# A decoder layer with two attentions: another order of the first fetches and projections, and eight PSUM banks outside attention

### Which function is being tuned?

```python
h = rmsnorm(x, g_mix)
q_sb, k_sb, v_sb, c_q, c_kv, k_rope = split(h @ w_in)         # 512, 512, 512, 384, 256, 32 columns
o_sb = stick_breaking_attention(q_sb, k_sb, v_sb)             # 8 heads of 64
q = rmsnorm(c_q, g_cq) @ w_uq                                 # 8 heads: 64 plain + 32 rotated
kv = rmsnorm(c_kv, g_ckv) @ w_ukv                             # k_nope, v_mla
q_rope, k_rope = apply_rope(q_rope, cos, sin), apply_rope(k_rope, cos, sin)
o_mla = mla_attention(q_nope, q_rope, k_nope, k_rope, v_mla)  # causal softmax
x = x + concat(rmsnorm(o_sb, g_sb_out), rmsnorm(o_mla, g_mla_out)) @ w_out
u = causal_depthwise_conv(rmsnorm(x, g_ffn) @ w_up, conv_w, conv_b)
x = x + (silu(gate) * val) @ w_down                           # D_FF 2816
return rmsnorm(x, g_final)
```

### What does the change do?

A list of its own for the start, y_first, replaces y_dense(-1). It has the order: rotation table of sequence 0, all four x tiles, norms and transposes, compressed projections (c), k (qk 4 to 7), v, then q (qk 0 to 3) with the whole latent expansion of unit 0 among it; y_dense(0) holds that expansion no more. The first four x tiles go to x1, where the output projection needs them later, and are not fetched again. The second sequence's table is built in the first latent attention. Both position tables are fetched at the head, the weights wait for the second x tile, gains are fetched later, and ScalarE waits for cw only in the first up projection. Outside attention (before the first, after the last) dense work takes all eight banks in turn.

```diff
+    def y_first():
+        mp = y_mp(0)
+        st = [("tab", 0, 0)] + [("xload", 0, i) for i in range(4)]
+        st += [("qn", 0, 0), ("qn", 0, 1), ("norm", 0, 0), ("tr", 0, 0), ("norm", 0, 1), ("qn", 0, 2), ("tr", 0, 1),
+               ("norm", 0, 2), ("qn", 0, 3), ("tr", 0, 2), ("norm", 0, 3), ("c", 0, 0), ("tr", 0, 3), ("c", 0, 1),
+               ("ctr", 0, 0), ("c", 0, 2), ("ctr", 0, 1), ("c", 0, 3), ("ctr", 0, 2), ("qk", 0, 4), ("ctr", 0, 3),
+               ("qk", 0, 5), ("krope", 0, 0), ("qk", 0, 6), ("qk", 0, 7), ("kstore", 0, 0)]
+        st += [("v", 0, i) for i in range(4)] + [("vstore", 0, 0)] + mp[:3]
+        for oc in range(4):
+            st += [("qk", 0, oc)] + mp[3 + 5 * oc:8 + 5 * oc]
+        return st + mp[23:]
...
-        mp = y_mp(u)
+        mp = y_mp(u if u else -1)
...
-    ORDER = y_dense(-1)
+    ORDER = y_first()
+    BEFORE = len(ORDER)
     for u in range(NU):
         ORDER += woven(x_sb(u), y_dense(u))
-        ORDER += woven(x_ml(u), y_up(u - 1) if u >= 1 else [])
+        ORDER += woven(x_ml(u), y_up(u - 1) if u >= 1 else [("tab", 0, 1)])
+    AFTER = len(ORDER)
...
-        bk.use(key, 5 + ny % 3, takers)
+        bank = 5 + ny % 3 if BEFORE <= place < AFTER else ny % 8
+        bk.use(key, bank, takers)
...
+        def x_of(u, i):
+            return xt[i % 2] if u else x1[:, i, :]
...
-            act.wait_ge(k_cw, 16)
...
+                    if u == 0 and i == 0 and half == 0:
+                        act.wait_ge(k_cw, 16)
...
-                    if u == 0:
-                        dve.wait_ge(d_trig, 2 * NSEQ)
+                    if T == 0:
+                        dve.wait_ge(d_trig, 2 * (b + 1))
...
+            pool.wait_ge(l_x1[1], 16)
             weights()
...
+                    if u == 0:
+                        if i == 0:
+                            sp.dma_start(out=invf, in_=invf_d[:, :]).then_inc(k_invf, 16)
+                            for k in range(NSEQ):
+                                sp.dma_start(out=posi[k], in_=pos_d[k, :, :]).then_inc(l_pos[k], 16)
+                        sp.dma_start(out=x1[:, i, :], in_=x_d[b, tb * 128:(tb + 1) * 128, :]).then_inc(l_x1[i], 16)
+                        if i == 0:
+                            sp.dma_start(out=gmix, in_=gmix_d[:, :]).then_inc(k_gmix, 16)
+                        if i == 1:
+                            sp.dma_start(out=cbf, in_=cb_d[:, :]).then_inc(k_cbf, 16)
+                        if i == 3:
+                            sp.dma_start(out=gcb, in_=gc_d[:, :]).then_inc(k_gcb, 16)
+                        continue
-                    if n >= 2:
+                    if n >= 6:
                         sp.wait_ge(d_xn, xn_c.at[("norm", (n - 2) // 4, (n - 2) % 4)])
...
-                elif kind == "xl":
+                elif kind == "xl" and u:
```

More of the change, by code:

```diff
@@ L169, in y_dense @@
                ("norm", n, 1), ("xload", n, 3), ("dn", d, 6), ("qn", n, 2), ("tr", n, 1), ("dn", d, 7), ("qn", n, 3),
-               ("norm", n, 2), ("dn", d, 8), ("tr", n, 2), ("dn", d, 9), ("norm", n, 3), ("tab", n, 0), ("dn", d, 10),
+               ("norm", n, 2), ("dn", d, 8), ("tr", n, 2), ("dn", d, 9), ("norm", n, 3), ("dn", d, 10),
                ("tr", n, 3), ("dn", d, 11), ("dn", d, 12), ("dn", d, 13), ("qe", d, 0), ("c", n, 0), ("dn", d, 14),
@@ L181, in y_dense @@
                ("htr", p, 2), ("hn", p, 3), ("v", n, 2), ("htr", p, 3), ("v", n, 3), ("vstore", n, 0)]
-        return [it for it in st if 0 <= it[1] < NU and (it[0] != "tab" or it[1] == 0)]
+        return [it for it in st if 0 <= it[1] < NU]
+    def y_first():
[9 more added lines that the diff above has]
+        return st + mp[23:]
     def woven(xs, ys):
@@ L237, in build_program @@
     kv_no, kv_end = {}, []
-    ny = 0
+    ny = place = 0
+    early = {}
     def ybank(key, takers=1):
         nonlocal ny
-        bk.use(key, 5 + ny % 3, takers)
+        bank = 5 + ny % 3 if BEFORE <= place < AFTER else ny % 8
+        if place < BEFORE:
+            early[bank] = key
+        bk.use(key, bank, takers)
         ny += 1
@@ L248, in slab @@
         slab_src.append((group, row))
-    for it in ORDER:
+    for place, it in enumerate(ORDER):
         kind, u, i = it[0], it[1], it[2]
@@ L435, in build_program @@
         tmp = gT_flat.bitcast(F32)
-        posi = tmp[:, 0:NB].bitcast(I32)
+        posi = [tmp[:, 16 * i:16 * i + NB].bitcast(I32) for i in range(NSEQ)]
         posf = tmp[:, 64:64 + NB]
@@ L451, in build_program @@
         st_w = [sem("st_w%d" % i) for i in range(WSLOTS)]
-        l_pos = sem("l_pos")
+        l_pos = [sem("l_pos%d" % i) for i in range(NSEQ)]
         l_w = [sem("l_w%d" % i) for i in range(WSLOTS)]
@@ L507, in wait_av, with x_landed @@
                 eng.wait_ge(s, v)
+        def x_of(u, i):
+            return xt[i % 2] if u else x1[:, i, :]
+        def x_landed(eng, u, i):
+            if u:
+                eng.wait_ge(l_xt[i % 2], 16 * (2 * (u - 1) + i // 2 + 1))
+            else:
+                eng.wait_ge(l_x1[i], 16)
         def slots_free(done, nw):
@@ L837, in scalar_program @@
                 elif kind == "tab":
[L838 to L841, removed]
+                    for which, dst in ((0, sin_t[i]), (1, cos_t[i])):
+                        act.wait_ge(d_trv, 2 * i + which + 1)
+                        act.activation(out=dst, in_=rt1, func=AF.Sin).then_inc(d_trig)
                 elif kind == "qn" and on_scalar(kind, u, i):
@@ L846, in scalar_program @@
                         act.wait_ge(d_sg, (u - 2) * NJ)
-                    act.wait_ge(l_xt[n % 2], 16 * (n // 2 + 1))
-                    square(out=junk, in_=xt[n % 2], scale=D ** -0.5, accum_out=stat[:, c:c + 1]).then_inc(d_ms)
+                    x_landed(act, u, i)
+                    square(out=junk, in_=x_of(u, i), scale=D ** -0.5, accum_out=stat[:, c:c + 1]).then_inc(d_ms)
                 elif kind == "norm":
@@ L1015, in vector_program @@
                 elif kind == "tab":
[L1016 to L1031, removed]
@@ new lines, in vector_program @@
+                    if i == 0:
+                        dve.wait_ge(k_invf, 16)
+                    dve.wait_ge(l_pos[i], 16)
+                    own.settle(dve.tensor_copy(posf, posi[i]))
+                    own.settle(mul(ang, invf.unsqueeze(1).to_broadcast([128, NB, 16]), posf.unsqueeze(2).to_broadcast([128, NB, 16])))
+                    for which, shift in ((0, 0.0), (1, 0.25)):
+                        own.settle(dve.tensor_scalar(out=rt0, in0=ang, scalar1=1.0 / TWO_PI, scalar2=shift, op0=ALU.mult, op1=ALU.add))
+                        own.settle(dve.tensor_copy(ki, rt0))
+                        own.settle(dve.tensor_copy(rt0, ki))
+                        if i or which:
+                            dve.wait_ge(d_trig, 2 * i + which)
+                        own.settle(dve.scalar_tensor_tensor(out=rt1, in0=rt0, scalar=-CW1, in1=ang, op0=ALU.mult, op1=ALU.add))
+                        own.settle(dve.scalar_tensor_tensor(out=rt1, in0=rt0, scalar=-CW2, in1=rt1, op0=ALU.mult, op1=ALU.add))
+                        if which == 1:
+                            own.settle(dve.tensor_scalar(out=rt1, in0=rt1, scalar1=math.pi / 2, scalar2=None, op0=ALU.add))
+                        dve.tensor_scalar(out=rt1, in0=rt1, scalar1=PI_SAFE, scalar2=-PI_SAFE, op0=ALU.min, op1=ALU.max).then_inc(d_trv)
@@ L1034, in vector_program @@
                     c = (n % 8) * 4
-                    dve.wait_ge(l_xt[n % 2], 16 * (n // 2 + 1))
-                    square(xn_free(("norm", u, i)), xt[n % 2], D, stat[:, c:c + 1]).then_inc(d_msv)
+                    x_landed(dve, u, i)
+                    square(xn_free(("norm", u, i)), x_of(u, i), D, stat[:, c:c + 1]).then_inc(d_msv)
                 elif kind == "norm":
@@ L1042, in vector_program @@
                     if on_scalar("qn", u, i):
-                        dve.wait_ge(l_xt[n % 2], 16 * (n // 2 + 1))
-                    dve.scalar_tensor_tensor(out=dst, in0=xt[n % 2], scalar=stat[:, c + 2:c + 3], in1=gmix, op0=ALU.mult, op1=ALU.mult).then_inc(d_xn)
+                        x_landed(dve, u, i)
+                    dve.scalar_tensor_tensor(out=dst, in0=x_of(u, i), scalar=stat[:, c + 2:c + 3], in1=gmix, op0=ALU.mult, op1=ALU.mult).then_inc(d_xn)
                 elif kind == "tr" and not on_scalar(kind, u, i):
@@ L1320, in sync_program @@
                     sp.dma_start(out=xt[n % 2], in_=x_d[b, tb * 128:(tb + 1) * 128, :]).then_inc(l_xt[n % 2], 16)
[L1321 to L1336, removed]
                 elif kind == "kstore":
@@ L1339, in sync_program @@
                         is_taken(sp, (u, "qk", oc))
+                    if u == 0:
+                        sp.dma_start(out=gob, in_=go_d[:, :]).then_inc(k_gob, 16)
                     sp.dma_start(out=ksb_d[b, :, :, T * 512:(T + 1) * 512].rearrange("a p c -> p a c"), in_=kst).then_inc(st_k, 16)
@@ L1348, in sync_program @@
                 elif kind == "mstore":
+                    if u == 0:
```

(8 more changed lines are left out.)

### What did one profiled run look like?

How to read it: one execution, slowest core, us unless ns; L and a number is a source line. 1 busy time by engine, 2 the same in 40 slices (tenths; PEclk the granted TensorE clock), 3 DMA queues, 4 the chain that set the end, 5 groups by cost and what they waited for, 6 DMA issues and landing times.

```text
span 2839.1 us, 64388 instructions; the slowest of 8 cores (2808.2 to 2839.1 us)
## 1 busy us (share of the span) xinstructions
PE 2285.4 (80%) x17568; PEld 1397.2 (49%) x17568; DVE 1509.9 (53%) x3230; ACT 1850.2 (65%) x4367; POOL 306.3 (11%) x355
## 2 busy tenths in 40 slices
PE   1667667877889888898878787989889887898677
PEld 1334344445554565544654465546554454546425
DVE  2233335653557645466347734675557534574574
ACT  2365756565767888787555577677767888783432
POOL 1000001310002100022002200120002100021021
PEclk8887889989999999999999999999999999999899
DMA  5623437947434333243444344444334232243433
GB/s 136 148 82 104 101 87 159 203 118 176 131 115 136 108 106 135 85 128 115 130 152 133 106 136 133 149 136 127 130 105 139 75 111 99 79 128 108 147 105 112
DMA packets 121268, 348.80 MB, mean 123 GB/s; under 512 B 12000, under 2 KB 44512, under 8 KB 120928
## 3 DMA queue, kind: packets, MB, share of 16 engines
q1 hardware_dynamic: 114592, 319.65, 35.5%
q0 software_dynamic: 6336, 25.04, 5.5%
HBM read 308.92 MB, written 60.75 MB: 130 GB/s over the span
## 4 chain that ended last, share of the span: by engine, by line
PE 52%; DVE 12%; issue 12%; ACT 10%; DMA 10%; POOL 2%; ACTq 1%; DVEq 1%; SPq 0%; POOLq 0%
PE pb L748 12%; PE pb L758 11%; PE pb L737 4%; PE pb L693 3%; PE pb L633 3%; PE pb L586 3%; DVE arena L1183 3%; DVE arena L1184 2%; PE pb L601 2%; POOL arena L1252 2%; PE pb L604 2%; DMA b_up<-arena 2%; DVE arena L966 2%; PE pb L653 2%; DMA arena<-x 2%
## 5 line engine op out<-in xcount | busy, mean ns | idle before, releaser
L748 PE MATMUL pb<-arena 128*128 128x512 bf16 x2816 | 676.3, 384 | 50.4 <-DVE arena L1184 47.6
L966 DVE TENSOR_TENSOR arena<-arena 128x512 bf16<-128x512 bf16 (+8 forms) x1298 | 341.0, 281 | 175.4 <-ACT arena L890 65.1
L748 PEld LDWEIGHTS pb<-arena 128*128 128x128 bf16 x2816 | 257.7, 98 | 357.2 <-issue 99.8
L932 ACT ACTIVATE arena<-pb,arena 128x512 f32<-128x512 f32 x352 | 275.7, 783 | 233.5 <-POOL arena L1252 220.7
L808 ACT ACTIVATE arena<-pb 128x512 f32<-128x512 f32 (+3 forms) x640 | 345.0, 539 | 102.0 <-PE pb L589 67.0
L817 ACT ACTIVATE arena<-pb 128x512 bf16<-128x512 f32 (+3 forms) x640 | 346.7, 542 | 90.2 <-PE pb L617 87.4
L836 ACT ACTIVATE arena<-pb 128x512 bf16<-128x512 f32 (+3 forms) x640 | 315.5, 547 | 117.5 <-PE pb L636 59.6
L827 ACT ACTIVATE arena<-arena 128x512 bf16<-128x512 f32 (+3 forms) x640 | 369.4, 577 | 22.4 <-DVE arena L966 19.5
L1252 POOL TENSOR_TENSOR arena<-arena 128x512 bf16<-128x512 f32 x176 | 223.6, 1271 | 1450.4 <-DVE arena L1192 1450.2
L758 PE MATMUL pb<-arena 128*128 128x256 bf16 x2816 | 340.2, 281 | 33.9 <-POOL arena L1252 16.2
L1183 DVE SCALAR_TENSOR_TENSOR arena<-pb,arena 128x511 f32<-128x511 f32 x352 | 263.0, 747 | 182.9 <-ACT arena L936 152.4
(11 more groups left out here) (97 smaller groups left out, 2778.7 us busy)
## 6 DMA issues: line engine op xcount, KB each, us to landing
arena<-b_up SPq DMA_DIRECT2D x154, 512.0 KB, 3.9
arena<-b_dn SPq DMA_DIRECT2D x56, 704.0 KB, 5.0
arena<-x SPq DMA_DIRECT2D x64, 512.0 KB, 6.4
arena<-b_in SPq DMA_DIRECT2D x42, 512.0 KB, 5.1
out<-arena SPq DMA_DIRECT2D x32, 512.0 KB, 3.0
arena<-b_out SPq DMA_DIRECT2D x28, 512.0 KB, 4.7
arena<-w_up POOLq DMA_DIRECT2D x22, 512.0 KB, 8.8
b_up<-arena SPq DMA_DIRECT2D x22, 512.0 KB, 9.1
```

The lines of the kernel that those rows point to most:

```text
L748: ins = pe.matmul(p[:], lhsT=wu[:, kc, part * 128:(part + 1) * 128], rhs=hF[:, kc, :], start=(kc == 0), stop=(kc == 7))
L966: return dve.tensor_tensor(out=out, in0=a, in1=b_, op=op)
```

### How fast was the old version?

| | before |
|---|---|
| median of runs | 2841.23 us |
| profiled execution | 2840.62 us, span of its slowest core 2839.1 us |
| spans of the 8 cores | 2808.2 to 2839.1 us |
| PE / ACT / DVE / POOL busy, share of the span | 80% / 65% / 53% / 11% |
| DMA over the span | 348.80 MB, mean 123 GB/s |
| DMA at 0 to 20, 20 to 40, 40 to 60, 60 to 80, 80 to 110 us | 173, 188, 122, 1, 171 GB/s |
| PE busy in those five stretches | 0, 2.16, 5.29, 12.02, 22.88 us |
| PE, DVE, ACT busy at 2720 to 2760 us | 30.22, 30.98, 15.75 us |

### What was predicted before the run?

The prediction took the kernel's start to be bound by waits in series. It counted 9 us from an earlier first attention, 20 from its shortening and 1 at the tail, about 30 us together, predicting 2810 us, range 2788 to 2828.

### What happened to the run time?

Change in run time: -0.28%.

The changed kernel takes 2838.46 us (median), before 2844.64 us in the same series. The ratio is 0.9972, 95% interval [0.9963, 0.9982]: 0.28% faster, or 8 us, where 31 us were forecast. The ratio takes only executions in which no die ran at a lowered clock, so it isn't the quotient of the two medians. The profiled execution of after has spans of 2805.8 to 2833.9 us on its eight cores.

A forecast was written before the change was run, and what follows sets the result against it.

The forecast's parts named there:

- the waits in series at the start: Before the first attention: small tables, table building and the k/v round trip delay work; v forecast near 67 us instead of 98.7.
- the first attention 9 us earlier: Start of first attention: four slots and about 171 GB/s put q slabs near 95 us, attention near 114 us.
- the first attention would get 20 us shorter: First attention: sheds 27 us of latent expansion, 20 counted because attention pieces run between them must still run.
- the round trip of k and v: Before first attention: TensorE stood 17.6 us for k and v stored and read back; q and latent expansion would fill it.
- eight banks change little in the tail: Tail: ScalarE waited 58.9 us for GpSimd's product, over double-buffered SBUF tiles, not banks; 1 us counted.
- The way to the other side: Start: fetches queue behind stores, q slabs land 30 us later, expansion delays attention as much as it saves; ends at 2850 us.

### Why was the prediction wrong?

The main cause: the change brought the first attention forward by 16.3 us, but took out of it the work that had covered the flight of the next unit's first x tiles, and these were now requested behind three constants that the change fetches late and the stores of the latent k and v. With the first two of these x tiles requested some 23 us earlier, and the constants and stores put behind the fourth, nothing else changed, the first attention took 93.0 us instead of 109.7, and the kernel stood at 0.9912 of the time before instead of 0.9972.

Point by point:

- That the waits in series at the start would go was right, and the forecast was too careful. It put the first attention 9 us earlier; it came 16.3 us earlier, the q weights being used from 80.3 us and not near 95. How much of this the eight banks gave is not shown, since no run took them away alone.
- That the first attention would get 20 us shorter, relieved of 27 us of latent expansion, is the step that failed. It got 3.1 us longer (109.7 us against 106.6). The forecast took the stage's other work as ready whenever it was wanted. In the kernel before, the expansion had covered the flight of the next unit's x. Once it stood ahead of attention, SyncE, which walks the same list in order, reached the x request only at 105.4 us, behind the constants and the latent stores, and TensorE stood 19.8 us.
- The size was off too. With x early the stage is 13.6 us shorter than before (93.0 against 106.6), not 20, and in both ScalarE waits about as long for x there (4.3 and 4.2 us). That part of the expansion had run in the gaps of attention fits these numbers; which gaps was not measured.
- The expansion ahead of attention was taken to fill the round trip of k and v, but that was over sooner. With the expansion put back into the first attention and the rest of the change kept, attention started as soon as k was back (TensorE waited 8.4 us for it), at 86.5 us instead of 105.2, so the new place costs 18.7 us of the start. The stage then took 108.8 us, 15.8 more than with the expansion ahead and x early, but of these up to 3.2 us are a longer wait for x. The old place is thus ahead by 2.9 us or more, and that run stood at 0.9916 with a late x tile still in it.
- The second rotation table was missing from the sum. Built in the middle of the first latent attention, it made that stage 6.5 us longer (40.8 against 34.3 us); built ahead of q, where TensorE waited for weights, it cost under 1 us, the stage took 34.3 us, and the kernel stood at 0.9950.
- GpSimd's clears were missing too. The change lets GpSimd wait for the second x tile ahead of them, so that they run beside the first table, and one VectorE operation of that table took 9.87 us. With the clears alone moved ahead of the wait it took 0.28 us, the first attention came 9.1 us earlier again, and the kernel stood at 0.9939. This loss is within the 16.3 us, which would have been more.
- That eight banks change little in the tail was right: from the last latent score matmul to the end it took 256.0 us before and after. TensorE did run ahead, its last up projection matmul came 12.5 us earlier against the end of latent attention (on the mean of cores, 2753.3 less 2565.9 after, 2773.9 less 2574.0 before), but ScalarE still waited 59.0 us for GpSimd, and the down projection waits for the last of GpSimd's products.
- The way to the other side was that the q weights land 30 us later and that the expansion, ahead of attention, delays it by as much as it saves there. The q weights came earlier than the forecast. The second half did come: 18.7 us of delay against at most 15.8 us saved.

In sum the forecast counted 9 + 20 + 1 = 30 us; measured were 16.3 - 3.1 - 6.5 + 1.4 = 8.1 us, the last term being the rest of the kernel behind the first unit's attention.

### What carries over to other kernels?

When work is taken out of a stage, ask what was in flight while it ran: its place in the order hid a transfer, and the request must move forward with it. In a list that several engines walk in order, look at what the issuing engine does just ahead of each load: with the first two x tiles already moved, two stores and three constants ahead of the third still cost 6.1 us of the stage (99.1 against 93.0 us), and one x tile's norm then held attention. Which of the five cost most was not separated. A small chain between two engines that swaps ScalarE's tables cost 6.5 us among softmax pieces here and under 1 us in a wait for a transfer. No run put these mends together, so what they give in sum is not shown.

### What did the runs show of the hardware that was not expected?

A VectorE operation over 128x256 float32 took 9.87 us while GpSimd cleared three tiles, and 0.28 us when these clears had run earlier; it ended at 22.66 us, 0.16 us after the last clear. The Trainium skill, page "SBUF — State Buffer", section "Who interferes with whom", says that VectorE and GpSimd share one port pair as an exclusive lock and that the loser blocks fully where a VectorE instruction uses that pair. The trace agrees that it blocks, and goes further than one instruction: the operation got through only after three clears in a row. The profile dates its start 0.94 us ahead of the first clear (12.79 and 13.73 us), so which of the two asked first is not shown. The weight fetches that GpSimd issued from 12.69 us were not what held it: with the clears moved, GpSimd issued the same fetches from 13.49 us beside VectorE operations of 0.29 us.

A head start kept about its size over the seven units that follow. In five runs that each changed a piece of the start (the second table ahead of q, the clears moved, two x tiles early, all x tiles early, the expansion back) the first attention of unit 1 came 6.0, 9.2, 10.5, 16.2 and 18.7 us earlier than in the changed kernel, on the mean of the cores, and by their ratios the kernels ended 6.3, 9.4, 12.5, 17.1 and 15.9 us earlier, with intervals of 5 to 10 us to either side.
